# A hybrid attention and FFN block on eight cores: merge additions and the residual moved to VectorE, norm products dropped, two ring slots added

## The edit

The three merge additions of GpSimd go to VectorE, each right behind its product. The products `gain_both` (both gains) and `x_gained` (x times the second gain) are no longer made; VectorE first makes `x1` half by half and then multiplies it by the second gain for the transposes, and half 1 stands behind the transposes of half 0 in the plan. GpSimd no longer adds x, nor splits piece 74. The freed memory holds two more raw slots, for pieces 47 and 48.

```diff
+TAIL_FROM = (47, 48)
-POOL_PIECES = (29, 32, 35, 74)
+POOL_PIECES = (29, 32, 35)
         self.put_all(wo(2, 0))
-        self.add("gain")
...
         self.add("residual", ga, gb)
-        self.add("x1", 0, ga)
         for h in range(2):
+            self.add("x1", h)
             self.turn(f"x1_{h}")
-        self.add("x1", 1, gb)
         self.fill(lag=0)
...
+            elif slots[n] in tail_places:
+                sp.wait_ge(scored, len(UNITS) - 2)
+                sp.wait_ge(km_lo_done, 2)
+                sp.wait_ge(turned, made("mq"))
...
     @block.vector, "merge", b > 0
-                    if 2 * h + b > 2:
-                        dve.wait_ge(merged_done, 2 * h + b - 2)
                     dve.tensor_tensor(term[:, b - 1, :], bank(g), gate, ALU.mult).then_inc(acc_freed[g % ACC], 1)
-                if (b, h) == (2, 1):
                     dve.wait_ge(*freed(g))
-                    dve.wait_ge(merged_done, 3)
-                    dve.tensor_tensor(merged[:, cut], merged[:, cut], term[:, 1, :], ALU.add).then_inc(merged_done, 1)
+                    if b == 2:
+                        dve.wait_ge(merged_done, 2 * h + 1)
+                    dve.tensor_tensor(merged[:, cut], merged[:, cut], term[:, b - 1, :], ALU.add)\
+                        .then_inc(merged_done, 1)
     "m_square"
-                dve.tensor_tensor(x1g[:, cut], bank(g), gain_both[:, cut], ALU.mult).then_inc(m_scaled, 1)
+                dve.tensor_tensor(x1[:, cut], bank(g), gains[:, 0, cut], ALU.mult).then_inc(acc_freed[g % ACC], 1)
     "residual"
-                for h in range(2):
-                    cut = slice(HALF * h, HALF * (h + 1))
-                    dve.scalar_tensor_tensor(out=x1g[:, cut], in0=x1g[:, cut], scalar=stat[:, 4:5],
-                                             in1=x_gained[:, cut], op0=ALU.mult, op1=ALU.add).then_inc(x1g_done, 1)
     "x1"
-                dve.scalar_tensor_tensor(out=x1[:, cut], in0=bank(g), scalar=stat[:, 4:5], in1=gains[:, 0, cut],
-                                         op0=ALU.mult, op1=ALU.mult).then_inc(acc_freed[g % ACC], 1)
+                dve.scalar_tensor_tensor(out=x1[:, cut], in0=x1[:, cut], scalar=stat[:, 4:5], in1=x_own[:, cut],
+                                         op0=ALU.mult, op1=ALU.add).then_inc(x1_done, 1)
+                dve.wait_ge(x1_done, h + 1)
+                dve.tensor_tensor(x1g[:, cut], x1[:, cut], gains[:, 1, cut], ALU.mult).then_inc(x1g_done, 1)
...
     @block.gpsimd
-            elif kind == "merge" and a[0] and a[:2] != [2, 1]:
-                ...
-                pool.tensor_tensor(merged[:, cut], merged[:, cut], term[:, b - 1, :], ALU.add).then_inc(merged_done, 1)
-            elif kind == "gain":
-                ...
-                pool.tensor_tensor(gain_both[:], gains[:, 0, :], gains[:, 1, :], ALU.mult).then_inc(gain_ready, 1)
-                pool.wait_ge(x_own_loaded, 16)
-                pool.tensor_tensor(x_gained[:], x_own[:], gains[:, 1, :], ALU.mult).then_inc(gain_ready, 1)
-            elif kind == "x1":
-                ...
-                pool.tensor_tensor(x1[:, cut], x1[:, cut], x_own[:, cut], ALU.add).then_inc(x1_done, 1)
```

More of the change, by code:

```diff
@@ L405, in build_program @@
     opened.update({("w", w): at for w, at in zip(HEADS_FROM, heads_places)})
+    tail_places = [heads_places[-1] + 1 + n for n in range(len(TAIL_FROM))]
+    opened.update({("w", w): at for w, at in zip(TAIL_FROM, tail_places)})
     slots, uses, before = [], [], []
@@ L458, in build_program @@
     gains = sb("gains", [P, 3, D])
-    gain_both, x_gained, x_own = (sb(n, [P, D]) for n in ("gain_both", "x_gained", "x_own"))
+    x_own = sb("x_own", [P, D])
+    raw_tail = sb("raw_tail", [P, len(TAIL_FROM), PIECE])
     room = ExitStack()
@@ L483, in build_program @@
     x1, x1g = term[:].rearrange("p a n -> p (a n)"), merged
-    part = x_gained
+    part = x_own
     room2.close()
@@ L564, in build_program @@
         sem(n) for n in ("km_hi_done", "km_lo_done", "vm_hi_done", "vm_lo_done"))
-    gated, weighted, merged_done = sem("gated"), sem("weighted"), sem("merged_done")
-    m_squared, m_meaned, m_rooted, m_scaled = (sem(n) for n in ("m_squared", "m_meaned", "m_rooted", "m_scaled"))
-    gain_ready = sem("gain_ready")
+    gated, merged_done = sem("gated"), sem("merged_done")
+    m_squared, m_meaned, m_rooted = (sem(n) for n in ("m_squared", "m_meaned", "m_rooted"))
     x1_done, x1g_done, x1_squared, x1_meaned, x1_rooted = (
@@ L584, in slot_of @@
             return raw_heads[:, at - heads_places[0], :]
+        if at in tail_places:
+            return raw_tail[:, at - tail_places[0], :]
         return raw_keys[:, at - RAW_SLOTS, :]
@@ L930, in _ @@
                 act.wait_ge(*used(w))
-                act.activation(x1[:, HALF * h:HALF * (h + 1)], bank(g), ACT.Square,
+                act.activation(x1g[:, HALF * h:HALF * (h + 1)], bank(g), ACT.Square,
                                accum_out=stat[:, h:h + 1]).then_inc(m_squared, 1)
@@ L1182, in _ @@
                 dve.wait_ge(m_squared, h + 1)
-                dve.wait_ge(gain_ready, 2)
+                dve.wait_ge(gains_loaded, 48)
                 cut = slice(HALF * h, HALF * (h + 1))
-                dve.tensor_tensor(x1g[:, cut], bank(g), gain_both[:, cut], ALU.mult).then_inc(m_scaled, 1)
+                dve.tensor_tensor(x1[:, cut], bank(g), gains[:, 0, cut], ALU.mult).then_inc(acc_freed[g % ACC], 1)
             elif kind == "residual":
+                for g in a:
+                    dve.wait_ge(*freed(g))
                 dve.wait_ge(m_rooted, 1)
-                dve.wait_ge(m_scaled, 2)
-                for h in range(2):
-                    cut = slice(HALF * h, HALF * (h + 1))
-                    dve.scalar_tensor_tensor(out=x1g[:, cut], in0=x1g[:, cut], scalar=stat[:, 4:5],
-                                             in1=x_gained[:, cut], op0=ALU.mult, op1=ALU.add).then_inc(x1g_done, 1)
+                dve.wait_ge(x_own_loaded, 16)
             elif kind == "x1":
-                h, g = a
+                h, = a
                 cut = slice(HALF * h, HALF * (h + 1))
-                dve.scalar_tensor_tensor(out=x1[:, cut], in0=bank(g), scalar=stat[:, 4:5], in1=gains[:, 0, cut],
-                                         op0=ALU.mult, op1=ALU.mult).then_inc(acc_freed[g % ACC], 1)
+                dve.scalar_tensor_tensor(out=x1[:, cut], in0=x1[:, cut], scalar=stat[:, 4:5], in1=x_own[:, cut],
+                                         op0=ALU.mult, op1=ALU.add).then_inc(x1_done, 1)
+                dve.wait_ge(x1_done, h + 1)
+                dve.tensor_tensor(x1g[:, cut], x1[:, cut], gains[:, 1, cut], ALU.mult).then_inc(x1g_done, 1)
             elif kind == "hidden":
@@ L1301, in _ @@
                 root(mem_ssq[:, t:t + 1], mem_msq[:, t:t + 1], mem_rstd[:, t:t + 1], mem_meaned, t + 1, mem_rooted)
-            elif kind == "merge" and a[0] and a[:2] != [2, 1]:
[L1303 to L1308, removed]
-                pool.tensor_tensor(merged[:, cut], merged[:, cut], term[:, b - 1, :], ALU.add).then_inc(merged_done, 1)
-            elif kind == "gain":
-                pool.wait_ge(gains_loaded, 48)
-                pool.tensor_tensor(gain_both[:], gains[:, 0, :], gains[:, 1, :], ALU.mult).then_inc(gain_ready, 1)
-                pool.wait_ge(x_own_loaded, 16)
-                pool.tensor_tensor(x_gained[:], x_own[:], gains[:, 1, :], ALU.mult).then_inc(gain_ready, 1)
             elif kind == "residual":
                 root_of_halves(0, m_squared, m_meaned, m_rooted)
-            elif kind == "x1":
-                h, g = a
-                cut = slice(HALF * h, HALF * (h + 1))
-                pool.wait_ge(*freed(g))
-                pool.tensor_tensor(x1[:, cut], x1[:, cut], x_own[:, cut], ALU.add).then_inc(x1_done, 1)
             elif kind == "x1_square":
```

## The program it belongs to

```python
h = rmsnorm(x, g_mix_pre)                       # x: (1, 1024, 1024), all float32
fq, fk, fv, flog, sq, sk, sv, mq, glog = split(h @ w_in)
y_fox = forgetting_attention(fq, fk, fv, log_sigmoid(flog + b_fgate)) @ w_o_fox   # 8 heads x 64
y_swa = sliding_window_attention(rope(sq), rope(sk), sv, sinks) @ w_o_swa         # 8 heads, 2 kv heads
y_mem = cross_attention(mq, rmsnorm(mem, g_mem) @ w_mem_kv) @ w_o_mem             # 4 heads x 128
gates = sigmoid(glog + b_branch).reshape(b, s, 3, 1024)
merged = gates[:, :, 0] * y_fox + gates[:, :, 1] * y_swa + gates[:, :, 2] * y_mem
x = x + rmsnorm(merged @ w_out, g_mix_post)     # "x1" in the kernel
a, c = split(rmsnorm(x, g_ffn_pre) @ w_ffn_in)  # 2 x 2816 columns
x = x + rmsnorm((silu(a) * c) @ w_ffn_out, g_ffn_post)
```

## Where the time went without the edit

| what | value |
|---|---|
| time, median of 3 runs | 406.92 us (402.88 to 408.18) |
| the profiled execution: its own time, its span | 400.32 us, 398.5 us |
| busy over the span: PE, DVE, ACT, POOL | 94%, 79%, 62%, 24% |
| DVE splits of pieces, L959, mean of one: from `raw`, `raw_keys`, `raw_heads` | 1433, 1413, 1441 ns |
| the same from `raw_heads` between 255 and 300 us, 6 of them | 2214 ns |
| POOL between 255 and 300 us: merge additions L1309, 3 | 2143 ns each |
| POOL L1313 `gain_both` from 268.13 us, L1315 `x_gained` from 271.47 us | 3.39 and 3.36 us |
| POOL L1248, the split of piece 74, from 287.59 us | 2.87 us |
| POOL L1231, L1234, L1236, the root of the first norm, from 290.54 us | 1.05, 0.26, 0.55 us |
| DMA share and rate, 310 to 330 us | 1.00, 335 GB/s |
| share of the chain that ended last: PE, DVE, ACT | 56%, 22%, 9% |

### One profiled run, no edit

One profiled execution on the slowest core, in us unless ns is written; L12 is line 12 of the kernel. 1 busy time (PEld: TensorE's weight loads), 2 busy tenths in 40 slices (PEclk: granted clock), 3 DMA queues, 4 the chain that ended last, 5 costly groups with the idle time before them and its releaser, 6 DMA issues.

```text
span 398.5 us, 4849 instructions; the slowest of 8 cores (395.5 to 398.5 us)
## 1 busy us (share of the span) xinstructions
PE 373.7 (94%) x1734; PEld 297.3 (75%) x1734; DVE 315.1 (79%) x349; ACT 249.0 (62%) x356; POOL 96.4 (24%) x76
## 2 busy tenths in 40 slices
PE   6699999999999989999998899996979999999994
PEld 6488878888888668876876788884867888888873
DVE  2766723855777986988789999999998999988983
ACT  1568533755555735654676897864567777677771
POOL 2286400000050661232445100057165000000001
PEclk9699999999999978999999999998889999999999
DMA  6999610740341783545638999999999999999501
GB/s 162 310 329 337 222 63 0 212 159 0 105 160 53 212 266 104 175 143 160 212 112 260 331 296 330 342 328 348 326 323 311 335 338 336 299 322 344 206 1 54
DMA packets 25544, 88.91 MB, mean 223 GB/s; under 512 B 2984, under 2 KB 3240, under 8 KB 25512
## 3 DMA queue, kind: packets, MB, share of 16 engines
q1 hardware_dynamic: 23616, 84.42, 65.1%
q10 hardware_dynamic: 1904, 4.18, 3.3%
HBM read 88.06 MB, written 0.52 MB: 222 GB/s over the span
## 4 chain that ended last, share of the span: by engine, by line
PE 56%; DVE 22%; ACT 9%; issue 7%; DMA 4%; SPq 0%; DVEq 0%; ACTq 0%; POOLq 0%; POOL 0%
DVE w_lo L959 13%; PE acc L1436 8%; PE acc L1430 8%; PE acc L1433 7%; PE acc L387 5%; PE acc L388 5%; PE acc L389 5%; DMA raw<-in_weights 4%; ACT w_hi L736 4%; PE turn_ps L1502 3%; PE wide L1413 2%; PE wide L1412 2%; PE wide L1418 2%; ACT fk L821 2%; DVE fk L1033 2%
## 5 line engine op out<-in xcount | busy, mean ns | idle before, releaser
L959 DVE TENSOR_TENSOR w_lo<-raw,w_hi 128x1024 fp32r<-128x1024 f32 x57 | 80.5, 1433 | 10.5 <-ACT w_hi L736 9.8
L959 DVE TENSOR_TENSOR w_lo<-raw_keys,w_hi 128x1024 fp32r<-128x1024 f32 x52 | 71.9, 1413 | 4.6 <-ACT w_hi L736 4.1
L736 ACT ACTIVATE w_hi<-raw 128x1024 fp32r<-128x1024 f32 x59 | 60.5, 1056 | 5.3 <-DMA raw<-in_weights 3.9
L736 ACT ACTIVATE w_hi<-raw_keys 128x1024 fp32r<-128x1024 f32 x54 | 54.9, 1052 | 1.1 <-PE acc L1436 1.1
L959 DVE TENSOR_TENSOR w_lo<-raw_heads,w_hi 128x1024 fp32r<-128x1024 f32 x27 | 37.9, 1441 | 2.5 <-ACT w_hi L736 2.1
L387 PE MATMUL acc<-w_hi,xg 128*128 128x512 f32 (+1 forms) x80 | 31.0, 388 | 6.5 <-DVE w_lo L959 6.5
L1290 POOL TENSOR_TENSOR prob<-prob,inv 128x1024 f32<-128x1024 f32 x11 | 20.8, 1894 | 56.2 <-DVE inv L1085 56.2
L388 PE MATMUL acc<-w_lo,xg 128*128 128x512 f32 (+1 forms) x80 | 30.8, 385 | 0.0
L389 PE MATMUL acc<-w_hi,xg 128*128 128x512 f32 (+1 forms) x80 | 30.7, 384 | 0.0
L1430 PE MATMUL acc<-w_hi,hT_hi 128*128 128x512 f32 x88 | 29.2, 413 | 0.1
L736 ACT ACTIVATE w_hi<-raw_heads 128x1024 fp32r<-128x1024 f32 x27 | 27.5, 1052 | 1.4 <-PE acc L1436 1.4
(11 more groups left out here) (229 smaller groups left out, 851.8 us busy)
## 6 DMA issues: line engine op xcount, KB each, us to landing
raw<-in_weights SPq DMA_DIRECT2D x59, 512.0 KB, 7.7
raw_keys<-in_weights SPq DMA_DIRECT2D x54, 512.0 KB, 9.9
raw_heads<-in_weights SPq DMA_DIRECT2D x27, 512.0 KB, 12.3
raw<-in_x_rows SPq DMA_DIRECT2D x8, 512.0 KB, 13.9
x_in<-in_x_blocks SPq DMA_DIRECT2D x6, 512.0 KB, 13.9
gate_bias<-in_b_branch ACTq DMA_DIRECT2D x6, 256.0 KB, 6.2
x_in<-in_x_blocks SPq DMA_DIRECT2D x4, 256.0 KB, 10.6
raw<-in_mem_rows SPq DMA_DIRECT2D x2, 512.0 KB, 6.2
```

The lines of the kernel that those rows point to most:

```text
L736: act.activation(out, in_, ACT.Copy).then_inc(signal, 1)
L959: dve.tensor_tensor(out, whole, f32(high), ALU.subtract).then_inc(signal, 1)
```

## Forecast, written ahead of the run

The prediction took VectorE, which hands TensorE its low parts, to bound the kernel where the change acts. 6.2 us gained less 3.0 lost made it about 3.2 us faster: 403.5 us, between 399.5 and 407.0 us.

## Measured

Run time went down by 0.65%.

| | before | after |
|---|---|---|
| median of 17 runs each | 401.70 us | 399.79 us |
| ratio after/before, 95% interval | | 0.9935, 0.9915 to 0.9954 |
| the profiled execution: its own time, its span | 400.32, 398.5 us | 398.38, 396.5 us |
| busy: PE, DVE, POOL | 94%, 79%, 24% | 93%, 78%, 19% |

The ratio leaves disturbed runs out; the medians are of all runs. The first three runs of the kernel before, whose median was 406.92 us, were among its slower ones. A ratio of 0.9935 on 401.7 us is 2.6 us less (1.8 to 3.4 us).

What follows compares the result with a forecast made beforehand.

Steps and rivals of the forecast that it cites:

- The stand of 3.5 us goes, and most of the low clock: 6.2 us gained: Where GpSimd's products held VectorE's splits: TensorE's 3.5 us stand and most of about 3 us lost at lower clock go.
- VectorE's saving (3.6 us): Splits fall back by 3.7 and about 2 us, less 2.1 us for three added additions: VectorE some 3.6 us earlier.
- The residual loses 2.5 us net: From the first x1 on: a 5.4 us chain and hand-overs replaces 2.1 us, about 0.8 us comes back; loss 2.5 us.
- Perhaps 0.5 us more at the lower clock: After the residual's longer stand, the lower clock costs perhaps 0.5 us more.
- The two ring slots give nothing: The two added raw slots bring no gain, as no load was waited for in this stretch.
- What is won here stays won: Elsewhere TensorE is busy nearly throughout, so time won in the stretch the change acts on is kept.

Runs made afterwards that it cites:

- a second pair of profiles: The changed kernel and the kernel before, both unedited, profiled in one later batch; first branch projection to the idle matmuls 35.17 us before, 30.22 after.
- the slower batches: Batches of edited and unedited changed kernels against the kernel before, which had medians of 410.2 and 412.6 us; the unedited changed kernel's ratio in the latter was 1.0009.
- the first comparison: The unedited changed kernel against the kernel before, 17 runs each at a clock of 0.97; medians 399.79 and 401.70 us, ratio 0.9935.

## Looking back

### Why the prediction was right in its mechanism and wrong in its starting time and in the size of one term

**What decided the measured outcome.** At a granted clock of 0.97 the changed kernel is 0.65% faster (ratio 0.9935, 0.9915 to 0.9954). The main cause is that GpSimd is quiet beside VectorE's splits: two splits that took 6.14 us beside two products on GpSimd now take 2.35 us, and TensorE's way from the first branch projection to the end of the output projection is 4.9 us shorter (35.45 to 30.54 us, and 35.17 to 30.22 us in a second pair of profiles), 2.6 us of it stands and the rest clock. It was tested by putting the two products back alone, with nobody reading them, into the changed kernel without its ring slots: the kernel became 0.42% slower (ratios to before 1.0048 against 1.0006), the stretch 2.3 us longer, and TensorE stood again for 1.8 us. That test ran at a clock of 0.92. The full size at 0.97, and what the additions and the products each give of it, was not tested; 4.9 us is read from the two pairs of profiles. Half of the gain goes back in the residual, where half 1 of x1 waits behind the transposes of half 0: 5.52 us became 8.09. With both halves made first it took 5.63 us, and the kernel was 0.57% faster than the one without ring slots and 0.54% faster than the one with the additions back on GpSimd, both of which keep the late half (8.04 and 8.02 us).

**The starting time was wrong.** The prediction was made as a time, 403.5 us: the median of three runs, 406.92 us, less about 3.2 us. In 17 runs the kernel before had a median of 401.7 us, so that 403.5 us lies above it: as a bare time it named a loss of 1.8 us, where the kernel became faster. This is the step that failed. The profiled execution, 400.32 us, stood in the same table and showed that 406.92 us was no firm base; as a difference the forecast was -3.2 us, and -2.6 us was measured.

**"The stand of 3.5 us goes, and most of the low clock: 6.2 us gained".** The mechanism was right, the term too large: 4.9 us. Of that 2.6 us were stands, where 3.5 had been put, and 2.3 us clock, where 2.7 had. In the profiled core 1.1 us of stand stayed, 0.67 us for the low part of a piece and 0.45 us for the last merged sum, which VectorE had already made before the change. The forecast had set VectorE's saving (3.6 us) against the stand (3.5 us), as if the one would cancel the other. But VectorE with its added work is still the slower engine here: a product, an addition and two splits take it 3.60 us (261.23 to 264.83 us of the changed kernel's timeline), and TensorE's twelve matmuls of two pieces, a pair every 0.46 us, take about 2.75 us, an estimate from the start times of its pairs. Its lead shrinks, and the first stand comes behind the split at 273.22, which stands right behind the last of the three moved additions (0.69 us).

**"The residual loses 2.5 us net", because half 1 of x1 waits behind the low part of half 0.** Right: 2.6 us. The stands are there, 1.90 and 2.89 us in the profiled core.

**"Perhaps 0.5 us more at the lower clock".** From the first FFN matmul to the end 97.65 us became 97.84: 0.2 us in the mean of the cores, and 97.62 became 98.15, 0.5 us, on the profiled one.

**"The two ring slots give nothing".** At a clock of 0.81 in this stretch the kernel with and without them ran at 1.0009 and 1.0012 of before. At full clock it was not tried alone, so a small share of the slots in the 2.6 us is not ruled out.

**"What is won here stays won".** At 0.97 it does. It was not foreseen that the gain depends on that clock. With the clock at about 0.81 during the branch projections the same two kernels ran at a ratio of 1.0009 (0.9994 to 1.0024): no gain. In the changed kernel TensorE then does not stand at all for low parts in this stretch, while the residual still takes 8.05 us. How much the stretch gains at a low clock is told by the kernel with both halves of x1 made first, at a clock of 0.90 to 0.93 over the span: its residual takes 5.63 us, hardly more than the 5.5 us of the kernel before at full clock, and yet it ran at 0.9949 (0.9926 to 0.9971) of the kernel before. So about 2 us of gain are left there, an estimate from that ratio, where full clock gives 4.9 us, and the changed kernel's residual takes 2.4 us of it back. The two products alone cost that stretch 2.3 and 1.5 us at the low clock. No profile of the kernel before at such a clock was taken, so its own stands there stay open.

### What to carry to other kernels

Price work that is moved to GpSimd by what it takes from VectorE: here an addition of 128x512 cost VectorE's splits 1.09 us on GpSimd and 0.69 us on VectorE itself, and two products of 128x1024 cost them 3.8 us. Where GpSimd must work, let it run beside VectorE operations that read PSUM: a multiplication took its usual 0.68 us there. When a chain crosses four engines, make all its inputs before the first crossing: making both halves first gave the residual back 2.4 us. And a forecast as a time needs a base that agrees with the profiled execution; here the base alone was off by more than the effect.

### What was unexpected about the hardware

Beside the two levels of 1.2 and 2.4 GHz the windows show a granted clock of 0.81 of full. With it a pair of 512-column matmuls starts every 0.52 us instead of 0.46. In one execution of the changed kernel it came in on every core between 295 and 300 us and stayed; in the slower batches it came and went from about 24 us on and lay over most of the branch projections; and in the first comparison most cores never had it, under the same matmuls. The three batches of the experiments ran on three different chips, so whether this belongs to the chip or to the hour is not told apart. Where it was on, the kernel before had a median of 410.2 and 412.6 us instead of 401.7, three to four times what the change moved. The Trainium skill, page "TensorE: Matmul & The Clock Gate", section "Seeing it yourself", describes a peak-current limit for a whole die at 13/16 of the clock, which is 0.81; the windows above agree in the value. In the second profile of the kernel before two cores of a die had 0.928 and 0.925 over the span and the other two of it 0.969 and 0.976, so there it did not hold for the whole die, and the measurement decides.
